# The second layer's feed-forward input as seven block products with stationary tokens, its weight sums on GpSimd

**Trace summary.** One profiled execution on the slowest core, in us unless ns is written; L12 is line 12 of the kernel. 1 busy time (PEld: TensorE's weight loads), 2 busy tenths in 40 slices (PEclk: granted clock), 3 DMA queues, 4 the chain that ended last, 5 costly groups with the idle time before them and its releaser, 6 DMA issues.

```text
span 1915.0 us, 25830 instructions
## 1 busy us (share of the span) xinstructions
PE 1742.5 (91%) x10950; PEld 1287.6 (67%) x10950; DVE 879.8 (46%) x1405; ACT 258.1 (13%) x563; POOL 404.1 (21%) x331
## 2 busy tenths in 40 slices
PE   6999999999999999999999999999999666665677
PEld 3888478888888878868888888778786222221234
DVE  3999568888884355683444213575323100000001
ACT  2000020000000121171000012251202000000000
POOL 2553045555642239000111011400000000000000
PEclk9999999999999999999999999999999888888889
DMA  9453334544441340025975461330076999999997
GB/s 396 162 207 110 110 142 166 175 159 162 158 187 61 119 212 1 7 97 214 403 255 202 165 247 44 144 126 12 17 279 287 429 427 428 427 429 428 428 428 331
DMA packets 49659, 420.41 MB, mean 220 GB/s; under 512 B 5536, under 2 KB 5936, under 8 KB 23312
## 3 DMA queue, kind: packets, MB, share of 16 engines
q1 hardware_dynamic: 30240, 345.27, 44.4%
q0 software_dynamic: 18880, 71.16, 10.6%
q10 hardware_dynamic: 432, 2.43, 0.4%
HBM read 417.79 MB, written 1.05 MB: 219 GB/s over the span
## 4 chain that ended last, share of the span: by engine, by line
PE 69%; DMA 20%; DVE 6%; issue 2%; ACT 1%; POOL 0%; SPq 0%; ACTq 0%; DVEq 0%; POOLq 0%
DMA A<-w_moe 17%; PE PS L1249 8%; PE PS L1216 8%; PE PS L1177 7%; PE PS L1259 7%; PE PS L1332 6%; PE PS L1715 4%; PE PS L1666 4%; PE PS L1311 4%; DVE SC L2075 3%; PE PS L1354 3%; PE PS L1506 2%; DMA ring<-w_moe 2%; PE PS L1994 1%; DMA ring<-w_ada 1%
## 5 line engine op out<-in xcount | busy, mean ns | idle before, releaser
L1506 PE MATMUL PS<-ring,X 128*32 128x512 f32 x672 | 107.1, 772 | 75.6 <-DMA ring<-w_moe 75.6
L2075 DVE SCALAR_TENSOR_TENSOR SC<-A,CS,SC 128x512 f32<-128x512 f32 x208 | 165.7, 851 | 12.1 <-DMA A<-ada 10.1
L1249 PE MATMUL PS<-A,ring 128*128 128x256 f32 x704 | 154.6, 380 | 0.3 <-ACT A L725 0.3
L1216 PE MATMUL PS<-ring 128*128 128x256 f32 x672 | 150.9, 380 | 0.0
L1249 PEld LDWEIGHTS PS<-A,ring 128*128 128x128 f32 x704 | 132.9, 190 | 20.3 <-issue 2.6
L1216 PEld LDWEIGHTS PS<-ring 128*128 128x128 f32 x672 | 126.9, 190 | 20.7 <-issue 3.9
L2349 DVE TENSOR_TENSOR A<-A,PS 128x512 f32<-128x512 f32 x8 | 5.5, 688 | 281.0 <-ACT A L823 281.0
L1506 PEld LDWEIGHTS PS<-ring,X 128*32 128x32 f32 x672 | 21.3, 126 | 156.5 <-DMA ring<-w_moe 104.1
L1216 PE MATMUL PS<-A,ring 128*128 128x256 f32 x504 | 112.3, 379 | 0.0
L1332 PE MATMUL PS<-A,ring 128*128 128x256 f32 (+1 forms) x384 | 111.6, 451 | 0.0
L530 POOL DMA_DIRECT2D ring<-ada x64 | 34.6, 541 | 358.8 <-DVE SC L2075 237.9
(11 more groups left out here) (418 smaller groups left out, 2700.7 us busy)
## 6 DMA issues: line engine op xcount, KB each, us to landing
ring<-w_moe SPq DMA_DIRECT2D x63, 2048.0 KB, 40.4
A<-w_moe SPq DMA_DIRECT2D x33, 2048.0 KB, 40.7
ring<-w_fin SPq DMA_DIRECT2D x44, 1024.0 KB, 6.7
ring<-ada POOLq DMA_DIRECT2D x64, 512.0 KB, 4.4
A<-ada POOLq DMA_DIRECT2D x64, 512.0 KB, 4.5
ring<-w_fout SPq DMA_DIRECT2D x16, 1408.0 KB, 7.2
ring<-w_conv SPq DMA_DIRECT2D x12, 1024.0 KB, 15.8
ring<-w_qkv SPq DMA_DIRECT2D x6, 2048.0 KB, 15.3
```

The lines of the kernel that those rows point to most:

```text
L1216: mm = pe.matmul(PS[:, bank, half * 256:half * 256 + 256], left[:, k], right[:, k], start=(k == 0), stop=(k == 3))
L1249: mm = pe.matmul(PS[:, 2 * (s % 3) + half, 0:SEQ], slot("fin1", s, k * 256 + half * 128, k * 256 + half * 128 + 128), h_of(k, SEQ), start= ...
L1506: mm = pe.matmul(PS[CAP * e:CAP * (e + 1), g, :], XG[:, k * P + e * CAP:k * P + (e + 1) * CAP], expert_slot(j + k, w, w + 512), start=(k = ...
L2075: ins = dve.scalar_tensor_tensor(out=ACC[:, i, :], in0=w, scalar=scale, in1=ACC[:, i, :], op0=ALU.mult, op1=ALU.add)
```

**Timings so far.**

- median time: 1919.08 us
- profiled execution, its span: 1916.69 us, 1915.0 us
- TensorE busy, share of the span: 1742.5 us, 91%
- VectorE, ScalarE, GpSimd busy: 879.8, 258.1, 404.1 us
- feed-forward input of layer 2, 894 to 1052 us: PE busy 157.35 of 158, VectorE 68.01, GpSimd 21.11
- feed-forward output of layer 2, 1052 to 1131 us: PE busy 78.73 of 79, VectorE 16.12, GpSimd 2.65
- from 1440 us to the end: DMA busy 95%, 404 GB/s
- L2075 on VectorE (`SC<-A,CS,SC`, 128x512): 945 ns at 392 to 640 us, 752 ns at 894 to 1131 us

**Computes.**

```python
def _swiglu(h, w_in, w_out):
    gate, up = jnp.split(h @ w_in, 2, axis=-1)
    return (jax.nn.silu(gate) * up) @ w_out
...
x = x + g2 * _swiglu(_modulate(_rms_norm(x, norm_ffn[i]), sh2, sc2), ffn_w_in[i], ffn_w_out[i])
```

**Modification.** The second layer's input takes 11 slots of 2 MB. Turn 0 is computed as before, two gate and two up blocks. Each of the turns 1 to 10 makes gate and up for 256 hidden columns by seven block products of four steps each, with the tokens stationary and 256 weight columns moving; the blocks are the halves of D against the two token halves. The four weight sums of a turn are 128x1024 tensors made on GpSimd, in two buffers; the token sums are made once on VectorE. The results have tokens on the partitions, so the product of gate and up is turned back by four transposes on TensorE and copied to `HID` on ScalarE. Of the conditioning's 12 groups, 8 stand in these turns and 4 in `ffn_out`.

```diff
-    ("fin1", 22, 2048, 11, 1),
+    ("fin1", 11, 4096, 4, 3),
...
+        H2 = A[:, 0:2048].rearrange("p (k s t) -> p k s t", k=KD, s=2)
+        F1T = A[:, 2048:4096].rearrange("p (i k t) -> p i k t", i=4, k=4)
+        F1W = [A[:, 9728:13824].rearrange("p (i k m) -> p i k m", i=4, k=4),
+               ring[:, 16384:20480].rearrange("p (i k m) -> p i k m", i=4, k=4)]
+        F1H = [A[:, o:o + 512].rearrange("p (q t) -> p q t", q=4) for o in (13824, 14336)]
+        F1G = ST3[:, 0:2, :].rearrange("p b (s g t) -> p (b s) g t", s=2, g=2)
+        FOUT1_BANKS = (3, 4, 5, 2)
+        F1_GROUPS = {0: 0, 1: 1, 2: 2, 3: 3, 5: 4, 6: 5, 7: 6, 8: 7}
+        FOUT1_GROUPS = {0: 8, 2: 9, 4: 10, 5: 11}
...
+        def fin1_weights(j):
+
+            w = slot("fin1", j, 0, 4096).rearrange("p (n k m) -> p n k m", n=2, k=KD)
+            return w[:, 0, 0:4], w[:, 0, 4:8], w[:, 1, 0:4], w[:, 1, 4:8]
...
-            with pool.Fori(0, NG - 1) as it:
-                group_loads(it, PG_BASE[2] + 1)
+
+            def fold_fin1(j):
+
+                a11, a12, a21, a22 = fin1_weights(j)
+                f = F1W[j % 2]
+                n = 4 * (j - 1)
+                slot_landed(pool, "fin1", j)
+                if j == 2:
+                    pool.wait_ge(sem("h_ready"), HB[3] + KD)
+                elif j > 2:
+                    pool.wait_ge(sem("product"), MMB["fin1"] + 3 * (j - 1))
+                pool.tensor_tensor(f[:, 0], a21, a22, ALU.add).then_inc(sem("pool_made"), 1)
+                pool.wait_ge(sem("pool_made"), FOLDS + 2 + n + 1)
+                pool.tensor_tensor(f[:, 1], f[:, 0], a11, ALU.subtract).then_inc(sem("pool_made"), 1)
+                pool.wait_ge(sem("pool_made"), FOLDS + 2 + n + 2)
+                pool.tensor_tensor(f[:, 3], a12, f[:, 1], ALU.subtract).then_inc(sem("pool_made"), 1)
+                pool.tensor_tensor(f[:, 2], a11, a21, ALU.subtract).then_inc(sem("pool_made"), 1)
+
+            fold_fin1(1)
+            fold_fin1(2)
+            group_loads(None, PG_BASE[2] + 1)
+            for j in range(3, 11):
+                fold_fin1(j)
+                if j - 2 in F1_GROUPS:
+                    group_loads(None, PG_BASE[2] + F1_GROUPS[j - 2] + 1)
+            for g in range(9, NG):
+                group_loads(None, PG_BASE[2] + g)
...
-                with act.Fori(0, 2) as it:
-                    for s in range(11):
-                        act.wait_ge(sem("product"), MMB["fin1"] + (it * 11 + (s + 1)))
-                        b = s % 3
-                        act.activation(ST3[:, b, 0:SEQ], PS[:, 2 * b, 0:SEQ], ACT.Silu).then_inc(sem("ffn_act"), 1)
+                act.wait_ge(sem("product"), MMB["fin1"] + 1)
+                act.activation(GATE, PS[:, 0, :], ACT.Silu).then_inc(sem("ffn_act"), 1)
+
+                def hidden(j):
+                    act.wait_ge(sem("tr_na"), 2 * HEADS1 + j)
+                    act.activation(HID[:, 512 * j:512 * j + 512], PS[:, 3 * (j % 2) + 1, :], ACT.Copy).then_inc(
+                        sem("pt_na"), 1)
+
+                for j in range(1, 11):
+                    act.wait_ge(sem("product"), MMB["fin1"] + 3 * j + 1)
+                    if j >= 2:
+                        act.wait_ge(sem("folded"), F1_BASE + 4 + 5 * (j - 2) + 1)
+                    act.activation(FIRST, PS[:, 7, (j % 2) * 256:(j % 2) * 256 + 256], ACT.Copy).then_inc(sem("ffn_act"), 1)
+                    if j >= 2:
+                        hidden(j - 1)
+                    act.wait_ge(sem("folded"), F1_BASE + 4 + 5 * j)
+                    act.activation(F1G[:, :, 0, :], F1G[:, :, 0, :], ACT.Silu).then_inc(sem("ffn_act"), 1)
+                hidden(10)
...
+            def fin1_turned(j):
+
+                pe.wait_ge(sem("hid_done"), 24 + j + 1)
+                for q in range(4):
+                    mm = pe.transpose(PS[:, 3 * (j % 2) + 1, q * P:(q + 1) * P], F1H[j % 2][:, q, :], ident)
+                mm.then_inc(sem("tr_na"), 1)
+
             def ffn_in():
-                for it in range(2):
-                    for s in range(11):
-                        slot_landed(pe, "fin1", s, it)
-
-                        pe.wait_ge(sem("hid_done"), it * 11 + (s + (1 if s < 2 else 0)) + 22)
-                        for half in range(2):
-                            for k in range(KD):
-                                if s == 0 and half == 0:
-                                    h_wait(3, k)
-                                mm = pe.matmul(PS[:, 2 * (s % 3) + half, 0:SEQ],
-                                               slot("fin1", s, k * 256 + half * 128, k * 256 + half * 128 + 128),
-                                               h_of(k, SEQ), start=(k == 0), stop=(k == KD - 1))
-                        mm.then_inc(sem("product"), 1)
-                        if s in (2, 4, 6, 8, 10):
-                            ada_sum(2, 5 * it + s // 2 - 1)
+                slot_landed(pe, "fin1", 0)
+                for g in range(2):
+                    for n in range(2):
+                        for k in range(KD):
+                            if g == 0 and n == 0:
+                                h_wait(3, k)
+                            w = n * 2048 + k * 256 + g * 128
+                            mm = pe.matmul(PS[:, g, n * 256:n * 256 + 256], slot("fin1", 0, w, w + 128), h_of(k, SEQ),
+                                           start=(k == 0), stop=(k == KD - 1))
+                    mm.then_inc(sem("product"), 1 + g)
+                for j in range(1, 11):
+                    slot_landed(pe, "fin1", j)
+                    a11, a12, a21, a22 = fin1_weights(j)
+                    f = F1W[j % 2]
+                    b = 3 * (j % 2)
+
+                    def fold(bank, half, tokens, weights):
+                        for k in range(4):
+                            mm = pe.matmul(PS[:, bank, half * 256:half * 256 + 256], tokens[:, k], weights[:, k],
+                                           start=(k == 0), stop=(k == 3))
+                        return mm
+
+                    if j >= 2:
+                        pe.wait_ge(sem("ffn_act"), 54 + 2 * (j - 1))
+                    fold(7, j % 2, H2[:, 0:4, 1], a11).then_inc(sem("product"), 1)
+                    if j == 2:
+                        pe.wait_ge(sem("hid_done"), 24 + 1)
+                    if j >= 3:
+                        pe.wait_ge(sem("pt_na"), 2 * HEADS1 + j - 2)
+                    fold(b + 1, 1, H2[:, 4:8, 1], a12)
+                    if j >= 2 and j - 2 in F1_GROUPS:
+                        ada_sum(2, F1_GROUPS[j - 2])
+                    pe.wait_ge(sem("pool_made"), FOLDS + 2 + 4 * j - 1)
+                    fold(b, 0, H2[:, 4:8, 0], f[:, 3])
+                    if j == 1:
+                        pe.wait_ge(sem("folded"), F1_BASE + 4)
+                    fold(b + 1, 0, F1T[:, 1], f[:, 1]).then_inc(sem("product"), 1)
+                    fold(b, 1, F1T[:, 3], a22)
+                    if j >= 2:
+                        fin1_turned(j - 1)
+                    fold(b + 2, 0, F1T[:, 0], f[:, 0])
+                    pe.wait_ge(sem("pool_made"), FOLDS + 2 + 4 * j)
+                    fold(b + 2, 1, F1T[:, 2], f[:, 2]).then_inc(sem("product"), 1)
...
-                pe.wait_ge(sem("hid_done"), 22 * 2 + 2)
-                for it in range(2):
-                    for s in range(4):
-                        if s == 2:
-                            ada_sum(2, 10 + it)
-                        slot_landed(pe, "fout1", s, it)
-
-                        pe.wait_ge(sem("res_done"), it * 4 + (RB["fout1"] + (s - 3)))
-                        for k in range(KF):
-                            mm = pe.matmul(PS[:, s, 0:SEQ], slot("fout1", s, k * 128, k * 128 + 128),
-                                           HID[:, k * SEQ:(k + 1) * SEQ], start=(k == 0), stop=(k == KF - 1))
-                        mm.then_inc(sem("product"), 1)
+                pe.wait_ge(sem("pt_na"), 2 * HEADS1 + 9)
+                for m in range(KD):
+                    if m - 1 in FOUT1_GROUPS:
+                        ada_sum(2, FOUT1_GROUPS[m - 1])
+                    slot_landed(pe, "fout1", m)
+                    if m >= 4:
+                        pe.wait_ge(sem("res_done"), RB["fout1"] + m - 3)
+                    for k in range(KF):
+                        if m == 0 and k == 14:
+                            fin1_turned(10)
+                        if m == 0 and k == 20:
+                            pe.wait_ge(sem("pt_na"), 2 * HEADS1 + 10)
+                        mm = pe.matmul(PS[:, FOUT1_BANKS[m % 4], 0:SEQ], slot("fout1", m, k * 128, k * 128 + 128),
+                                       HID[:, k * SEQ:(k + 1) * SEQ], start=(k == 0), stop=(k == KF - 1))
+                    mm.then_inc(sem("product"), 1)
...
-                with dve.Fori(0, 2) as it:
-                    for s in range(11):
-                        dve.wait_ge(sem("ffn_act"), it * 11 + (54 + s + 1))
-                        b = s % 3
```

(59 more changed lines are left out.)

**Outcome.** New time over old: 1.0041, so close to no change.

The changed kernel takes 1927.47 us (median, 1925.31 to 1928.08), the kernel before, measured beside it, 1919.38 us: ratio 1.0041, 95% interval 1.0031 to 1.0051. It is 8 us slower, where 8 us less was forecast. The profiled execution took 1925.31 us, its span 1923.2 us.

A forecast was written before the change was run, and what follows sets the result against it. The prediction took TensorE to bound the second layer's input, with GpSimd stopping the gain short of its ceiling: 13.5 us a turn, 9 us gained in ten, less about 1 for the first sums, giving 1911 us, range 1905.5 to 1918.

The forecast's parts named there:

- TensorE's saving: Second layer's input: 40 products fewer at 0.438 us, 17.5 us, against 40 added transposes, 4.4 us in all.
- a ceiling of 13 us: Whole kernel: the most the change could gain, with a TensorE turn of 12.26 + 0.44 + 0.3 = 13.0 us.
- Four transposes: TensorE, each changed turn: one record of 128 columns each, estimated at 0.11 us each, 0.44 us a turn.
- GpSimd's work: Changed turns: four sums of 9.4 to 11.7 us, plus 2.2 us of load issues in eight turns; 11.6 to 13.9 us.
- The step that failed: Changed turns: GpSimd, its loads waiting for VectorE, sits at TensorE's pace or just above; 13.5 us a turn.
- The way to a slower kernel that the forecast named: Changed turns: VectorE and GpSimd slow each other further, a turn of 14.6 us, about 1921 us; slower had chance 0.08.
- the tie by the loads: Changed turns: GpSimd waits with its loads for VectorE, tying the two engines in the 14.6 us turn.
- What lies behind the chain: Rest of the kernel, expert loads too: waits for this chain and moves with it, nothing given back later.

**Why the forecast of a gain became a loss.**

**The main cause.** VectorE became the limit of the input stage. In each of the seven folded turns that carry a conditioning group it has nine operations whose inputs all lie in SBUF (the product of gate and up, and eight conditioning steps), and beside GpSimd's 128x1024 sums such an operation gets through only when a GpSimd instruction ends: 2.6 to 2.7 us in place of 0.5 to 0.76. A turn that TensorE could do in 13.06 us took 16.36, longer than the 14.35 us of the two slots that it replaced. Either half alone shows it: with the conditioning steps cut to 16 of 512 columns the turn fell to 13.06 us and the kernel to 1904.3 us, with the weight sums cut to 16 of 256 columns to 13.06 and 1905.1 us, where the kernel before, measured beside them, took 1918.3 us.

**TensorE's saving was sized rightly.** The forecast took 28 products, four transposes and a conditioning sum for 13.0 us a turn and a ceiling of 13 us for the kernel. Those two shortened kernels measured 13.06 us and came out 14.0 and 13.2 us below the kernel before. Four transposes took 0.44 us, as estimated from their single record.

**GpSimd's work was sized rightly, too.** The forecast gave it 11.6 to 13.9 us a turn; it took 10.0 us of sums and 2.2 of load issues. It was not short of throughput; it stood idle for about 4 us in the turn.

**The step that failed** is the sentence that GpSimd, with its loads waiting for VectorE, would sit at TensorE's pace or just above, 13.5 us a turn. VectorE's turn was never added up. It was only priced as a risk, with a step growing from 752 to 945 ns, an average of the first layer over steps beside sums and steps between them, there beside instructions of half the size. The single step beside a 128x1024 sum takes 2.6 to 2.7 us. The trace of the kernel before already showed this: in the first layer a step took 1.75 us beside sums of 1.59 and 1.71 us, and 0.74 when the sums were over.

```profile
443.97 1.75 DVE L2075 SCALAR_TENSOR_TENSOR SC<-A,CS,SC 128x512 f32<-128x512 f32 x1
...
445.13 1.71 POOL L576 TENSOR_TENSOR ring<-ring 128x512 f32<-128x512 f32 x1
...
460.04 0.74 DVE L2075 SCALAR_TENSOR_TENSOR SC<-ring,CS,SC 128x512 f32<-128x512 f32 x1
```

With the measured lengths VectorE's turn adds up: 3.5 us for five operations that read PSUM and a wait for ScalarE's silu, 8.0 us for three operations held by sums, 4.8 us for six at 0.76 with their gaps, together 16.3 us of the 16.36 measured. The way to a slower kernel that the forecast named, the two engines slowing each other, was the right mechanism, at 14.6 us a turn and 1921 us; its size was off, and the tie by the loads that it added is not what cost the time, as the next paragraph shows.

**Why nothing else caught it up.** GpSimd's next sums stand behind its loads, the loads behind VectorE's steps, and so in the turns with a group the sums started (955.51 us) just as VectorE began to put the products together (955.37 us). That order looks like the culprit, but isn't the cause: with a second set of buffers for the conditioning weights, so that no load waited, the kernel took 1930.3 us, against 1918.3 us of the kernel before: the sums lay over still more of VectorE's steps, and seven turns took 110.2 us, as in the changed kernel (110.1). Nor does a finer interleaving help much: with each sum in two instructions the kernel took 1923.1 us, as VectorE's steps beside sums fell to about 1.6 us each but six were held in place of three, and the sums took 11.9 us in place of 10.0.

**What kind of contention.** A step of 16 columns beside a sum took 2.32 us and one of 512 columns 2.57; operations that read PSUM kept their 0.69 and 0.42 us beside the same sums. So it is a turn-taking by instruction, not a sharing of bandwidth, and an input in PSUM escapes it. The Trainium skill, "SBUF — State Buffer", section "Who interferes with whom", states such a rule: a VectorE instruction with two SBUF inputs contends with a GpSimd instruction that reads SBUF, `tensor_scalar` can contend through its two-port mode, and the one that issues second blocks until the other's instruction is over. The traces agree, with 2.73 us for the two-input product and 2.57 us for the one-input `tensor_scalar`, 0.69 and 0.49 us without sums.

**Where the 8 us lie.** The input stage grew from 158.07 to 164.93 us and began 0.1 us later; the stage behind it, with two more conditioning sums and the last transposes, took 1.2 us more. About 1.6 us of the input stage's growth is TensorE's fallen clock in the last turn, told at the end. The second block then started 8.2 us later, and the end moved by as much. What lies behind the chain moved with it, as forecast, only the other way.

**What to carry to other kernels.**

Before work is handed to GpSimd, add up VectorE's turn as well: count its operations without a PSUM input that will run beside the new GpSimd instructions, and price each at the full length of one such instruction, as 128x1024 and 128x512 sums showed here, not at an average that mixes disturbed and undisturbed ones. A busy share that leaves room (VectorE was busy for 68 of 158 us here) does not show it. A run that cuts one engine's work to a few columns and keeps its waits tells which of two coupled engines is the limit and what the change could give at best: here 13 to 14 us.

**What the runs showed of the hardware that was not expected.**

After TensorE had stood for 2.6 us its clock fell for a short while, though not at once. Windows of the changed kernel, 952 to 960 us (start and end, length, then busy us of TensorE, weight loads, VectorE, ScalarE and GpSimd with record counts, the granted clock as a share of 2.4 GHz, DMA share, GB/s):

```profile
952.00:954.00 2.00, 0.10 (x1) 0.00 (x0) 1.82 (x4) 0.00 (x0) 0.74 (x2) 1.00 1.02 436
...
955.00:956.00 1.00, 1.00 (x12) 0.86 (x5) 0.90 (x2) 0.00 (x0) 0.98 (x2) 1.00 0.83 348
956.00:957.00 1.00, 1.00 (x4) 0.80 (x4) 0.90 (x3) 0.00 (x0) 1.00 (x1) 0.55 1.00 406
957.00:958.00 1.00, 1.00 (x4) 0.82 (x3) 0.42 (x1) 0.54 (x2) 0.92 (x2) 0.50 1.03 422
...
959.00:960.00 1.00, 1.00 (x5) 0.86 (x4) 1.00 (x1) 0.00 (x0) 1.00 (x1) 0.74 1.04 426
```

TensorE worked again from 954.73 us, at 2.4 GHz until 956 and then at 1.2 GHz (0.50) until past 959 us. After a stand of 1.54 us, before 971.08 us in the next turn, it did not fall. The fall at 956 us cost nothing, since VectorE set the turn: this turn took 16.36 us and the one before it, with the clock at 1.00 throughout, 16.37. In the last turn it did cost. TensorE stood 4.52 us until 1047.88 us, and the 24 records behind that lay on the chain of waits and took 7.06 us, where 24 such records had taken 5.45 us at full clock from 1030.35 us:

```profile
1030.35 5.45 PE L1320 MATMUL PS<-ring,A 128*128 128x256 f32 x24
...
1048.29 7.06 PE PS L1320 x24
...
1049.00:1050.00 1.00, 1.00 (x4) 0.82 (x3) 0.93 (x3) 0.00 (x0) 0.00 (x0) 0.50 0.89 303
```

These 1.6 us are part of the 8 us, and they too follow from VectorE's group, for which TensorE stood.
